# A hybrid decoder layer: depthwise conv with two time steps a column and blended halves, attention units begun one unit earlier and finished one unit later

## The chip, the cores and the metric

The kernel runs on the 8 cores of one Trainium2 chip. Each core computes 2048 of the 16384 positions, and no core talks to another. The metric is the time on the device of the slowest core, in microseconds; three runs were timed.

## The reference, cut to what matters

One mixer layer. The input is normed and projected to queries, keys, values, an attention gate, a GLU value, a GLU gate and a conv gate. Attention (16 heads of 64, 2 key heads, window 128, a sink per head) and the conv branch are computed side by side, gated, put next to each other and projected back.

```python
h = val * sigmoid(gate)                          # GLU, 1024 channels
h = depthwise_conv(h, w_dw, taps=31, causal) + b_dw
h = silu(layer_norm(h, ln_g, ln_b))              # over the 1024 channels
conv = (h @ w_pw + b_pw) * silu(g_conv)
attn = sliding_window_attention(q, k, v, sinks) * silu(g_attn)
y = concat([attn, conv]) @ w_out + b_out
x = x + rms_norm(y)
```

## The kernel before

A core works through two superblocks of 1024 positions, one after the other. In each, x is normed, transposed and projected to keys, values and queries; then come the attention gates (`L899`, 8 chunks of 128 channels in two halves of 512 positions), and then the stage that the change rewrites.

That stage is a loop over 8 channel chunks c. A pass of it, called a round here, has three GLU groups of up to 352 positions, each with 16 value matmuls (`L944`), 16 gate matmuls (`L954`), an eviction by ScalarE for either (`L947`, `L957`) and a product on VectorE (`L962`). Then the depthwise conv of chunk c-1 runs (`conv_taps`). The GLU output of a chunk goes to DRAM (`conv_store`) and comes back with four time shifts in four blocks of 32 partitions (`conv_shuffle`); a matmul of 128 by 32 diagonal weights (`L998`, the weights made by `L979`) sums four taps for 32 channels, and eight of these in four column blocks give 512 positions: 64 matmuls a chunk for both halves. ScalarE evicts with the bias (`L1005`) and squares (`L1014`); GpSimd adds up sums and squares over the chunks (`L1015`, `L1017`).

Between the groups stand calls of `tick()`, which advance 16 attention units (a key head and a block of 128 queries each) by steps: `att_s` (scores `L1030` into four PSUM banks, masked select `L1036`, max `L1044`, small operations `L1047` and `L1050`), then `att_e` inside the GLU groups (eight exps on ScalarE `L1057`, a small one `L1063`), `att_n` two ticks after the scores (denominator `L1068`, `L1070`, normalising on GpSimd `L1071`), `att_d` (a transposing DMA of the probabilities on SyncE's queue), `att_t` five ticks after the scores (two masked copies, `L1082`), `att_o` six after (value product `L1094`, gated eviction `L1099`). A unit's scores, exps and so on fall on every second tick, so two units pass in a round.

Each engine works through its own list in the order in which the program emits it; an instruction that waits holds all behind it on its engine. After the loop come the conv gates (`gconv`, `L1157`), the last conv chunk, the LayerNorm (`ln_chunk`: VectorE `L1211`, `L1214`, then Silu on ScalarE `L1217`, chunk after chunk between the conv gates), the pointwise matmuls (`L1245`, evicted by `L1250`) and the output projection (`L1276`).

Of the kernel before, what the change touches and what calls it, by code (L numbers as in the profile page):

```python
# [6 lines left out]
F32 = mybir.dt.float32  # L7
# [222 lines left out]
C_ID = 89  # L230
NCA = C_ID + 128
C_MCUR = NCA
C_MPREV = C_MCUR + 128
C_MSEL = C_MPREV + 128
C_MADD = C_MSEL + 128
C_WDW = C_MADD + 128
C_EYE4 = C_WDW + 8 * 32
NCP = C_EYE4 + 32

# [26 lines left out]
def build_program():  # L266
# [17 lines left out]
    with cx:  # L284
# [44 lines left out]
        cpb_ = own([NCP - NCA], F32, "cpb")  # L329
# [9 lines left out]
        tail = own([8, 32], BF16, "tail")  # L339
# [46 lines left out]
        scr = nc.dram_tensor("scr", [2, 128, HW], BF16, kind="Internal").ap()  # L386
# [36 lines left out]
        rs = mk(O_CV, [4, HW], BF16)  # L423
        hglu = [mk(O_CV + 8704 + i * 2560, [HW], BF16) for i in range(2)]
# [143 lines left out]
        def superblock(s):  # L568
# [136 lines left out]
            if s == 0:  # L705
# [46 lines left out]
                def f_N(n):  # L752
# [93 lines left out]
                def f_QR(n):  # L846
# [47 lines left out]
            for c in range(8):  # L894
                for t2 in range(2):
                    b = nbank()
                    c0 = xcol(s, 1) + t2 * 512
                    for k in range(16):
                        cx.op('pe', lambda e, k=k, b=b, c0=c0, c=c: e.matmul(  # L899
                            out=bank[b], lhsT=wga[c // 4].ap[:, k, (c % 4) * 128:(c % 4 + 1) * 128],  # L900
                            rhs=xv[:, k, c0:c0 + 512], start=(k == 0), stop=(k == 15)),
                            R=[wga[c // 4]] + xts[1 + 4 * t2:5 + 4 * t2], W=[BK[b]])
                    cx.op('act', lambda e, b=b, t2=t2, c=c: e.activation(
                        out=gateA[c].ap[:, t2 * 512:(t2 + 1) * 512], in_=bank[b], func=AF.Silu,
                        bias=cp[:, C_BGA + c:C_BGA + c + 1]), R=[BK[b], cpa], W=[gateA[c]])
                    drain()
                if c == 3:
                    wgl = [wload(w_in, 2304), None, None, None]
            wgl[1] = wload(w_in, 2304 + 512)
# [12 lines left out]
            rot["list"] = [0, 1, 3]  # L922
# [7 lines left out]
            def glu_group(c, gi):  # L930
                ue = 2 * c + gi // 2 if gi != 1 else None
# [28 lines left out]
                if ue is not None:  # L960
                    att_e(ue, 1)
                cx.op('dve', lambda e: e.scalar_tensor_tensor(  # L962
                    out=hg.ap[:, h0:h0 + n], in0=u.ap[:, 0:n], scalar=1.0, in1=v.ap[:, 0:n], op0=ALU.add, op1=ALU.mult),
                    R=[u, v], W=[hg])

            def glu_fin(c):
                hg = hglu[c % 2]
                if s == 0:
                    cx.op('dve', lambda e: e.tensor_scalar(
                        out=hg.ap[:, 0:32], in0=hg.ap[:, 0:32], scalar1=cp[:, C_FLAG:C_FLAG + 1], scalar2=None,  # L970
                        op0=ALU.mult), R=[hg, cpa], W=[hg])
                    cx.op('pool', lambda e: e.tensor_copy(out=tail.ap[:, c, :], in_=hg.ap[:, SUP:SUP + 32]),
# [542 lines left out]
```

How the kernel before makes its waits and increments, by code:

```python
            def run(e):  # L170
                for o in ops[eng_name]:
                    waits = o.waits
                    attach = None
                    if eng_name in ('dve', 'pool') and o.fn is not None and o.dma is None and waits:
                        attach = waits[-1]
                        waits = waits[:-1]
                    for d in waits:
                        if d[0] == 'eng':
                            e.wait_ge(esem[d[1]], ops[d[1]][d[2]].rank)
                        else:
                            e.wait_ge(d[1].sem, d[2])
                    if o.fn is None:
                        continue
                    ins = o.fn(e)
                    if attach is not None:
                        if attach[0] == 'eng':
                            ins._wait_ge(esem[attach[1]], ops[attach[1]][attach[2]].rank)
                        else:
                            ins._wait_ge(attach[1].sem, attach[2])
                    if o.dma is not None:
                        ins.then_inc(o.dma.sem, 16)
                    elif o.marked:
                        ins.then_inc(esem[eng_name], 1)
```

## Time and profile before

| what | value |
|---|---|
| runs | 1062.65, 1062.01, 1059.55 us; median 1062.01 |
| profiled execution | span 1058.9 us on the slowest core (1049.1 to 1058.9); no other time of it is shown |
| TensorE matmuls busy | 1007.3 us (95%) |
| VectorE, ScalarE, GpSimd busy | 545.9, 402.8, 215.1 us (52, 38, 20%) |
| superblock 1: gates until 168 us, GLU stage | 168.2 to 342.0 us, TensorE busy 163.50 |
| conv gates, LayerNorm, pointwise, then output | 342 to 433, 433 to 559 us |
| superblock 2: projections and gates, GLU stage | 559 to 684, 684.0 to 849.0 us |
| conv gates, LayerNorm, pointwise, then output | 849 to 940, 940 to 1059 us |

A busy share says how long an engine worked, not whether others waited for it; for that the chain of waits follows the work back from the last instruction to whatever released each step. The median of the runs is 3.1 us above the span of the profiled execution.

### The profile page before, as it was taken

How to read it: one execution, taken by the hardware profiler on the slowest of the kernel's cores; microseconds unless marked ns; L12 is line 12 of the kernel's file. 1: busy time of each engine (PE TensorE's matmuls, PEld its weight loads, DVE VectorE, ACT ScalarE, POOL GpSimd, SP SyncE). 2: the span in 40 equal slices, each digit the busy share in tenths (PEclk: the TensorE clock that was granted, in tenths of full speed). 3: DMA queues.
4: the chain of work that ended last, by engine and by line, in shares of the span. 5: the costliest groups of instructions: out<-in, count | busy, mean ns of one | idle time of the engine just before them, and what ended most of it. 6: DMA issues, size and time to landing. Idle time of an engine off the chain costs nothing.

```text
span 1058.9 us, 17240 instructions; the slowest of 8 cores (1049.1 to 1058.9 us)
## 1 busy us (share of the span) xinstructions
PE 1007.3 (95%) x6625; PEld 534.6 (50%) x6682; DVE 545.9 (52%) x921; ACT 402.8 (38%) x999; POOL 215.1 (20%) x216
## 2 busy tenths in 40 slices
PE   4899999898999999999999999989999899999996
PEld 2785445454555444445544644455566544444443
DVE  5475203576767294267545640146777638433334
ACT  4441123564565362045321221255665545302112
POOL 1180000244444400000000000013454450000000
PEclk9999999998999999999999999999999999999999
DMA  8968544598898889978597423376788976983435
GB/s 220 229 151 143 100 80 85 127 192 161 172 211 175 178 185 169 235 176 200 102 145 155 80 41 69 71 171 151 172 195 181 214 171 144 185 163 63 77 71 109
DMA packets 68402, 156.69 MB, mean 148 GB/s; under 512 B 45681, under 2 KB 46065, under 8 KB 57969
## 3 DMA queue, kind: packets, MB, share of 16 engines
q0 software_dynamic: 8928, 80.74, 43.6%
q1 hardware_dynamic: 59394, 74.85, 27.4%
q8 instruction: 54, 0.88, 0.3%
q14 instruction: 26, 0.21, 0.1%
HBM read 188.99 MB, written 36.83 MB: 213 GB/s over the span
## 4 chain that ended last, share of the span: by engine, by line
PE 68%; DVE 13%; ACT 7%; DMA 6%; issue 3%; POOL 2%; SPq 0%; ACTq 0%; DVEq 0%
PE psum L1276 19%; PE psum L899 10%; PE psum L1157 10%; PE psum L1245 5%; PE psum L668 5%; ACT arena L1057 5%; DMA arena<-arena 4%; PE psum L944 3%; PE psum L954 3%; DMA arena<-x_ext 2%; DVE arena L1044 2%; DVE psum L1036 2%; PE psum L664 2%; PE psum L651 2%; DVE arena L1082 2%
## 5 line engine op out<-in xcount | busy, mean ns | idle before, releaser
L1276 PE MATMUL psum<-arena 128*128 128x512 bf16 x939 | 207.2, 379 | 1.1
L1276 PEld LDWEIGHTS psum<-arena 128*128 128x128 bf16 x960 | 93.6, 98 | 111.4
L944 PE MATMUL psum<-arena 128*128 128x352 bf16 (+1 forms) x768 | 125.6, 318 | 0.0
L954 PE MATMUL psum<-arena 128*128 128x352 bf16 (+1 forms) x768 | 120.7, 310 | 0.0
L1057 ACT ACTIVATE arena<-psum,arena 128x128 f32<-128x128 f32 x256 | 94.0, 367 | 55.4 <-DVE arena L1047 37.3
L1157 PE MATMUL psum<-arena 128*128 128x512 bf16 x498 | 110.1, 379 | 1.2 <-issue 0.5
L899 PE MATMUL psum<-arena 128*128 128x512 bf16 x502 | 110.5, 379 | 0.5
L944 PEld LDWEIGHTS psum<-arena 128*128 128x128 bf16 x768 | 74.2, 100 | 44.6 <-issue 7.1
L1036 DVE COPY_PREDICATED psum<-arena,psum 128x1024 f32<-128x1024 uint16 x32 | 38.7, 1210 | 109.6 <-PE psum L1030 109.6
L954 PEld LDWEIGHTS psum<-arena 128*128 128x128 bf16 x768 | 75.1, 98 | 37.7
L1294 ACT ACTIVATE arena<-arena 128x2048 bf16<-128x2048 f32 x15 | 28.6, 1909 | 152.2 <-DVE arena L1279 152.2
L1071 POOL TENSOR_TENSOR arena<-arena 128x1024 bf16<-128x1024 f32 x32 | 60.5, 1890 | 119.4 <-DVE arena L1070 119.4
L1157 PEld LDWEIGHTS psum<-arena 128*128 128x128 bf16 x512 | 49.8, 98 | 61.4 <-issue 2.4
L1279 DVE TENSOR_TENSOR arena<-psum,arena 128x512 f32<-128x512 f32 x60 | 41.3, 689 | 76.2 <-PE psum L1276 66.8
L899 PEld LDWEIGHTS psum<-arena 128*128 128x128 bf16 x512 | 50.0, 98 | 59.9
L962 DVE SCALAR_TENSOR_TENSOR arena<-arena 128x352 bf16<-128x352 f32 (+1 forms) x48 | 24.9, 520 | 101.0 <-ACT arena L957 101.0
L152 POOL DMA_DIRECT2D arena<-w_in x33 | 18.6, 570 | 230.0 <-PE psum L899 108.8
L998 PE MATMUL psum<-arena 128*32 128x512 bf16 x1024 | 58.4, 379 | 0.0
L668 PE MATMUL psum<-arena 128*128 128x512 bf16 x249 | 56.2, 379 | 1.4 <-ACT arena L828 0.8
L1245 PE MATMUL psum<-arena 128*128 128x512 bf16 x252 | 55.4, 379 | 0.2
L947 ACT ACTIVATE arena<-psum,arena 128x352 f32<-128x352 f32 (+1 forms) x48 | 26.1, 545 | 76.5 <-PE psum L944 74.3
L527 ACT ACTIVATE arena<-arena 128x2048 bf16<-128x2048 f32 x17 | 32.5, 1912 | 57.8 <-DMA arena<-x_ext 57.8
(143 smaller groups left out, 1265.8 us busy)
## 6 DMA issues: line engine op xcount, KB each, us to landing
arena<-w_in POOLq DMA_DIRECT2D x12, 2048.0 KB, 15.8
arena<-x_ext SPq DMA_DIRECT2D x18, 1024.0 KB, 12.2
arena<-w_in POOLq DMA_DIRECT2D x15, 1024.0 KB, 10.3
out<-arena POOLq DMA_DIRECT2D x15, 1024.0 KB, 8.2
arena<-w_out POOLq DMA_DIRECT2D x6, 2048.0 KB, 19.7
scr<-arena SPq DMA_DIRECT2D x16, 264.0 KB, 3.0
arena<-scr SPq DMA_DIRECT2D x16, 264.0 KB, 4.1
arena<-scr SPq DMA_DIRECT2D x16, 263.8 KB, 5.6
```

Source lines behind the costliest of these rows:

```text
L668: cx.op('pe', lambda e, k=k: e.matmul(out=bank[b], lhsT=xv[:, k, c0:c0 + 128], rhs=wq.ap[:, k, :], start=(k == 0), stop=(k == 15)), R=[wq, ...
L899: cx.op('pe', lambda e, k=k, b=b, c0=c0, c=c: e.matmul(out=bank[b], lhsT=wga[c // 4].ap[:, k, (c % 4) * 128:(c % 4 + 1) * 128], rhs=xv[:, ...
L944: cx.op('pe', lambda e, k=k: e.matmul(out=bank[bv][:, 0:n], lhsT=wbuf.ap[:, k, o:o + 128], rhs=xv[:, k, st:st + n], start=(k == 0), stop=( ...
L954: cx.op('pe', lambda e, k=k: e.matmul(out=bank[bg][:, 0:n], lhsT=wbuf.ap[:, k, o + 128:o + 256], rhs=xv[:, k, st:st + n], start=(k == 0), ...
L998: cx.op('pe', lambda e, m=m, g=g, o=o: e.matmul(out=bank[by][32 * g:32 * (g + 1), :], lhsT=dg.ap[:, m, g, :], rhs=rs.ap[:, g, o:o + 512], ...
L1036: cx.op('dve', lambda e: e.copy_predicated(out=SV[:, :, 0, :], mask=msel_u.unsqueeze(1).broadcast_to([128, 8, 128]), data=SV[:, :, 1, :]), ...
L1057: cx.op('act', lambda e, h=h: e.activation(out=eu.ap[:, h, :], in_=SV[:, h, 0, :], func=AF.Exp, scale=0.125, bias=st["nm"].ap[:, h:h + 1], ...
L1071: cx.op('pool', lambda e: e.tensor_tensor(out=pu.ap, in0=eu.ap, in1=st["rden"].ap.unsqueeze(2).broadcast_to([128, 8, 128]), op=ALU.mult), ...
L1157: cx.op('pe', lambda e, k=k, b=b, c0=c0: e.matmul(out=bank[b], lhsT=wgc[c // 4].ap[:, k, (c % 4) * 128:(c % 4 + 1) * 128], rhs=xv[:, k, c0 ...
L1245: cx.op('pe', lambda e, k=k, b=b, t2=t2, c2=c2: e.matmul(out=bank[b], lhsT=wpw[c2 // 4].ap[:, k, (c2 % 4) * 128:(c2 % 4 + 1) * 128], rhs=z ...
L1276: cx.op('pe', lambda e, k=k: e.matmul(out=bank[b], lhsT=MIX.ap[:, k, j * 128:(j + 1) * 128], rhs=wo[n][k][0].ap[:, wo[n][k][1], :], start= ...
L1279: cx.op('dve', lambda e: e.tensor_tensor(out=y.ap[:, n * 512:(n + 1) * 512], in0=bank[b], in1=bout.ap[:, n * 512:(n + 1) * 512], op=ALU.ad ...
```

## The change

*Conv.* The GLU product writes its 1024 positions split into even and odd ones (`hglu` becomes two planes). The shuffle puts eight time shifts into eight blocks of 16 partitions, with 16 channels each. One matmul then takes eight shifts of 16 channels and makes an even and an odd output step for them in its 32 columns, so that a matmul yields two time steps a column. A chunk takes 32 matmuls in two groups (`conv_mm`, h = 0 and 1). In the PSUM bank of either group, half of the rows belong to even and half to odd steps; with masks of ones and zeros, ScalarE evicts the first bank into both outputs and VectorE adds the second bank (two blends a chunk). The odd output then has its channel halves of 16 swapped; constants for it are swapped as well, and after the LayerNorm a `stream_shuffle` on VectorE swaps the odd half back. The pointwise eviction puts even and odd positions back in order. The weights are made by GpSimd. The squares and sums of chunk c are taken in round c+2, behind its first GLU group.

*Attention.* Unit 0's scores run before the last two gate groups; its exps, and unit 1's scores, before the first GLU group. Each GLU group holds the exps of a unit one later than before. Masked copies and value product come seven and eight ticks after the scores, with three transposed buffers for two.

*Constants.* The band masks come by a converting DMA on GpSimd's queue; the rope tables are emitted behind the copies of the gain.

```diff
 def glu_group(c, gi):
-    ue = 2 * c + gi // 2 if gi != 1 else None
+    ue = 2 * c + gi // 2 + 1 if gi != 1 and 2 * c + gi // 2 < 15 else None
...
-        out=hg.ap[:, h0:h0 + n], in0=u.ap[:, 0:n], scalar=1.0, in1=v.ap[:, 0:n], op0=ALU.add, op1=ALU.mult),
+        out=hg.ap[:, :, h0 // 2:(h0 + n) // 2], in0=u.ap[:, 0:n].rearrange("p (t b) -> p b t", b=2),
+        scalar=1.0, in1=v.ap[:, 0:n].rearrange("p (t b) -> p b t", b=2), op0=ALU.add, op1=ALU.mult),
...
 def make_diag(c):
-    cx.op('dve', lambda e: e.tensor_tensor(
+    cx.op('pool', lambda e: e.tensor_tensor(
...
 def conv_shuffle(c):
-    for i in range(4):
-        cx.dma('sp', rs.ap[32 * i:32 * (i + 1), :, 0:HW - i],
-               scr[c % 2].rearrange("(g p) n -> p g n", p=32)[:, :, i:HW], s_rs, R=[scr_t[c % 2]], W=[rs], group=True)
+    for i in range(8):
+        cx.dma('sp', rs.ap[16 * i:16 * (i + 1), :, 0:NSH - 3],
+               scr[c % 2].rearrange("(g p) b n -> p g b n", p=16)[:, :, i % 2, i // 2:i // 2 + NSH - 3],
+               s_rs, R=[scr_t[c % 2]], W=[rs], group=True)
+def conv_mm(c, h):
+    dg = diag[c % 2]
+    by = nbank()
+    for m in range(4):
+        for q in range(4):
+            cx.op('pe', lambda e, m=m, q=q: e.matmul(
+                out=bank[by][32 * q:32 * (q + 1), :], lhsT=dg.ap[:, 2 * q + h, m, :],
+                rhs=rs.ap[:, 2 * q + h, 1 + 4 * m:513 + 4 * m], start=(m == 0), stop=(m == 3),
+                tile_position=(0, 32 * q)), R=[dg, rs], W=[BK[by]])
+    return by
+def conv_taps(c):
+    bx = conv_mm(c, 0)
+    for p in range(2):
+        cx.op('act', lambda e, ysl=ysl, p=p, cb=cb: e.activation(
+            out=ysl.ap, in_=bank[bx], func=AF.Identity, scale=half(p, 0), bias=cp[:, cb + c:cb + c + 1]),
+            R=[BK[bx], cpa], W=[ysl])
+    bz = conv_mm(c, 1)
+    for p in range(2):
+        cx.op('dve', lambda e, ysl=ysl, p=p: e.scalar_tensor_tensor(
+            out=ysl.ap, in0=bank[bz], scalar=half(p, 1), in1=ysl.ap, op0=ALU.mult, op1=ALU.add),
+            R=[BK[bz], cpa, ysl], W=[ysl])
+def conv_sums(c):
...
...
 def tick():
-    for lag_, f in ((6, att_o), (5, att_t), (2, att_n), (0, att_s)):
+    for lag_, f in ((8, att_o), (7, att_t), (2, att_n), (0, att_s)):
...
+for c in range(8):
+    for t2 in range(2):
+        if c == 7 and t2 == 0:
+            tick()
+        gate_group(c, t2)
...
+att_e(0, 0)
+att_e(0, 1)
+tick()
 tick()
 for c in range(8):
     glu_group(c, 0)
+    if c > 1:
+        conv_sums(c - 2)
     tick()
     glu_group(c, 1)
...
     make_diag(c)
     if c > 0:
-        conv_taps(c - 1, 0)
-        conv_taps(c - 1, 1)
+        conv_taps(c - 1)
     conv_shuffle(c)
     tick()
-    att_d(2 * c + 1)
+    if c < 7:
+        att_d(2 * c + 2)
...
 def ln_chunk(c):
+    if t2:
+        cx.op('dve', lambda e, zsl=zsl: e.stream_shuffle(
+            out=zsl.bitcast(F32), in_=zsl.bitcast(F32), mask=SWAP), R=[zT[c]], W=[zT[c]])
```

## Rows read from the trace of the kernel before

**Rows 1.** Busy time by stage (core, window, then engines): second superblock's GLU stage.

```profile
684.00:849.00 165.00, 157.31 (x1452) 93.64 (x1454) 110.24 (x167) 97.56 (x346) 64.17 (x52) 0.99 0.80 179
```

**Rows 2.** Chain of waits, 744 to 770 us: shares by line, and one piece.

```profile
by line: ACT arena L1057 19.1%; DVE arena L1044 14.3%; DVE psum L1036 13.1%; DVE arena L979 8.7%; issue 8.7%; DVE arena L1047 8.6%; DVE arena L1099 6.9%; DVE arena L1082 5.0%; DVE arena L1068 4.7%; ACT arena L957 4.0%; DVE arena L962 3.9%; 
...
756.18 0.60 DVE arena L1099
```

**Rows 3.** Timeline of a round (start, duration, engine, line), 744 to 768 us.

```profile
744.44 0.61 PE L1030 MATMUL psum<-arena 64*128 64x256 bf16 x8
...
755.07 0.55 ACT L957 ACTIVATE arena<-psum,arena 128x352 f32<-128x352 f32 x1
...
757.01 1.21 DVE L1036 COPY_PREDICATED psum<-arena,psum 128x1024 f32<-128x1024 uint16 x1
...
759.82 0.37 ACT L1057 ACTIVATE arena<-psum,arena 128x128 f32<-128x128 f32 x1 [1.12 <-DVE arena L1047]
...
764.25 0.20 ACT L1063 ACTIVATE arena<-arena 128x8 f32<-128x8 f32 x1
...
764.68 0.61 PE L1030 MATMUL psum<-arena 64*128 64x256 bf16 x8
...
766.64 1.21 DVE L1036 COPY_PREDICATED psum<-arena,psum 128x1024 f32<-128x1024 uint16 x1
```

**Rows 4.** Same timeline: GpSimd, and L1047 with and without it.

```profile
747.42 1.26 POOL L1015 TENSOR_TENSOR arena<-arena 128x512 f32<-128x512 f32 x1
...
748.91 1.02 DVE L1047 SCALAR_TENSOR_TENSOR arena<-arena 128x8 f32<-128x8 f32 x1
...
749.87 1.90 POOL L1071 TENSOR_TENSOR arena<-arena 128x1024 bf16<-128x1024 f32 x1
...
759.51 0.17 DVE L1047 SCALAR_TENSOR_TENSOR arena<-arena 128x8 f32<-128x8 f32 x1
```

**Rows 5.** Groups by line over the whole span: busy, mean ns.

```profile
L998 PE MATMUL psum<-arena 128*32 128x512 bf16 x1024 | 58.4, 379 | 0.0
...
L1250 DVE SCALAR_TENSOR_TENSOR arena<-psum,arena 128x512 bf16<-128x512 f32 x32 | 24.0, 750 | 42.9 <-PE psum L1245 42.9
...
L1014 ACT ACTIVATE arena<-arena 128x512 f32<-128x512 f32 x28 | 17.7, 631 | 3.1 <-ACT arena L1005 0.4
...
L797 DVE TENSOR_TENSOR arena<-psum,arena 128x256 f32<-128x256 f32 x9 | 3.8, 420 | 8.7 <-PE psum L790 8.7
```

**Rows 6.** TensorE and ScalarE timelines: where the GLU stages begin and end.

```profile
168.12 0.50 PE L1030 MATMUL psum<-arena 64*128 64x256 bf16 x5
...
173.62 1.28 ACT L1057 ACT_TABLE_LOAD   x1 [0.93 <-DVE arena L1047]
...
342.18 3.19 PE L1157 MATMUL psum<-arena 128*128 128x512 bf16 x14 [0.16 <-ACT arena L1005]
...
683.03 0.50 PE L1030 MATMUL psum<-arena 64*128 64x256 bf16 x5
...
848.95 3.40 PE L1157 MATMUL psum<-arena 128*128 128x512 bf16 x15 [0.16 <-issue]
```

**Rows 7.** Timelines near 255 us: a late mask, the matmuls after it, SyncE's queue.

```profile
253.15 0.62 PE L1094 MATMUL psum<-arena 128*32 128x512 bf16 x4 [2.83 <-DVE arena L1082]
...
255.59 1.73 SPq L152 DMA_DIRECT2D arena<-scr  x4
...
256.34 4.31 PE L944 MATMUL psum<-arena 128*128 128x352 bf16 x16
```

**Rows 8.** Timeline of LayerNorm's end, 372 to 442 us.

```profile
389.37 0.69 DVE L1214 TENSOR_TENSOR arena<-arena 128x512 f32<-128x512 f32 x1
...
390.22 0.81 ACT L1217 ACTIVATE arena<-arena 128x512 bf16<-128x512 f32 x1 [0.57 <-DVE arena L1214]
...
400.00 0.69 DVE L1214 TENSOR_TENSOR arena<-arena 128x512 f32<-128x512 f32 x1
...
405.51 27.79 PE L1245 MATMUL psum<-arena 128*128 128x512 bf16 x126
```

More of the change, by code:

```diff
@@ L229 @@
 C_INVF = 81
-C_ID = 89
+C_LO = 89
+C_BDW1 = 91
+C_LNG1 = 99
+C_LNB1 = 107
+C_ID = 115
 NCA = C_ID + 128
[L232 to L235, printed above, removed]
+C_MADD = NCA
 C_WDW = C_MADD + 128
-C_EYE4 = C_WDW + 8 * 32
-NCP = C_EYE4 + 32
+C_EYE = C_WDW + 8 * 64
+NCB = C_EYE + 16
+C_MCUR = NCB
+NCP = C_MCUR + 384
+NSH = HW // 2
+SWAP = [(i + 16) % 32 for i in range(32)]
 class Buf:
@@ L328, in build_program @@
         cpa = own([NCA], F32, "cpa")
-        cpb_ = own([NCP - NCA], F32, "cpb")
+        cpb_ = own([NCB - NCA], F32, "cpb")
         cst_bf = own([3, 128], BF16, "cst")
@@ L892, in superblock, with gate_group @@
             wga[1] = wload(w_in, 1792)
[L894 to L909, printed above, removed]
+            def gate_group(c, t2):
+                b = nbank()
+                c0 = xcol(s, 1) + t2 * 512
+                for k in range(16):
+                    cx.op('pe', lambda e, k=k: e.matmul(
+                        out=bank[b], lhsT=wga[c // 4].ap[:, k, (c % 4) * 128:(c % 4 + 1) * 128],
+                        rhs=xv[:, k, c0:c0 + 512], start=(k == 0), stop=(k == 15)),
+                        R=[wga[c // 4]] + xts[1 + 4 * t2:5 + 4 * t2], W=[BK[b]])
+                cx.op('act', lambda e: e.activation(
+                    out=gateA[c].ap[:, t2 * 512:(t2 + 1) * 512], in_=bank[b], func=AF.Silu,
+                    bias=cp[:, C_BGA + c:C_BGA + c + 1]), R=[BK[b], cpa], W=[gateA[c]])
+                drain()
             eb = [mk(O_AT + i * 4096, [8, 128], F32) for i in range(2)]
@@ new lines, in conv_sums @@
+            def conv_sums(c):
+                for p in range(2):
+                    ysl = yT[c][p]
+                    yss = ysum[p]
+                    qss = qsum[p]
+                    if c == 0:
+                        cx.op('pool', lambda e, yss=yss, ysl=ysl: e.tensor_copy(out=yss.ap, in_=ysl.ap), R=[ysl], W=[yss] + mixhi)
+                        cx.op('act', lambda e, qss=qss, ysl=ysl: e.activation(out=qss.ap, in_=ysl.ap, func=AF.Square),
+                              R=[ysl], W=[qss] + mixhi)
+                    else:
+                        sb_ = sq[p]
+                        cx.op('act', lambda e, sb_=sb_, ysl=ysl: e.activation(out=sb_.ap, in_=ysl.ap, func=AF.Square),
+                              R=[ysl], W=[sb_])
+                        cx.op('pool', lambda e, yss=yss, ysl=ysl: e.tensor_tensor(out=yss.ap, in0=yss.ap, in1=ysl.ap, op=ALU.add),
+                              R=[ysl, yss], W=[yss])
+                        cx.op('pool', lambda e, qss=qss, sb_=sb_: e.tensor_tensor(out=qss.ap, in0=qss.ap, in1=sb_.ap, op=ALU.add),
+                              R=[sb_, qss], W=[qss])
```

123 lines of the change are left out of this document (62 added, 61 removed).

## The prediction

> **What bounds the kernel now.** I read the stage table first, then the chain of waits inside one round, then the timeline of that round. By busy time TensorE looks like the limit: in the GLU-and-attention stage of the second superblock it works 157.3 of 165.0 us [rows 1]. The change halves TensorE work there, so the question is whether TensorE sets the pace. The chain of waits over a round and a bit [rows 2] has no TensorE piece among its leaders: it runs through ScalarE's exps (L1057), VectorE's max, select and small operations (L1044, L1036, L1047), the weights builder (L979), the eviction of the value product (L1099), and back to ScalarE.
>
> The timeline shows why [rows 3]. The scores of all units use the same four PSUM banks, so unit u+1's scores follow unit u's last exp, and its select L1036 follows on VectorE whatever stands ahead of it in VectorE's order. A round holds two units. First half: the small exp that ends a unit starts at 764.25, the next select at 766.64, 2.39 us later; in between VectorE runs L979, L1099 and L1068. Second half: the gate eviction L957 at 755.07, which stands behind the exps, leads through the GLU product and L1099 to the select at 757.01. From there 2.81 us to the first exp (759.82) and 4.43 us of exps to 764.25. These links touch each other without a wait on TensorE. So the round of 20.24 us (scores at 744.44 and 764.68) is a ring of ScalarE and VectorE, and TensorE's own 20 us happen to match it.
>
> **The change, part by part.**
>
> *Conv matmuls.* 1024 of them take 58.4 us of TensorE [rows 5], 3.65 us for each of 16 channel chunks; the new ones have the same shape, 32 for 64. That takes off 1.8 us a chunk. In the rounds TensorE isn't the limit, so it counts only for the chunk after the loop, where conv stands between two gate groups: 2 x 1.8 = **-3.6 us**.
>
> *First half of a round.* L979 leaves VectorE (to GpSimd, where its nearest row is L1071, 1.9 us [rows 4], into a gap ahead of the next unit's normalising). Two blends come, and they wait: for ScalarE's two evictions, which stand behind the exps. From the end of the exps: 0.10, one eviction 0.75, two blends (L1250 has their form, 0.75, less 0.08 of overlap: 0.67 each), L1099 0.60 [rows 2], then 0.31 for the small operations: 3.10 for 2.39, +0.7 us. Bounds: +0.0 if blends cost what L979 did and the eviction overlaps, +1.0 if the second eviction holds the second blend.
>
> *Second half.* The two squares (L1014, 0.63; 0.53 each when back to back) ran while VectorE was busy with the select; now they stand in ScalarE's order between a unit's exps and the evictions of the next GLU group, on the ring: +1.06 us. Bounds: 1.0 to 1.3.
>
> *GpSimd's sums.* L1047 takes 0.17 us alone and 1.02 while GpSimd works through sums and L1071 [rows 4]: a small VectorE operation waits for the GpSimd operation in flight. Now: in the first half L1071 goes first and one sum follows, busy until 0.17 + 1.89 + 1.26 = 3.3 us after the select starts; L1047 is due at 2.5 and loses 0.65 for today's 0.85: -0.2. In the second half three sums start 0.8 us after the exps, then a weight load's issue (0.57) and L1071, until 7.0; L1047 is due at 6.1 and loses 0.95, where today it loses nothing. Bounds of both together: -0.85 to +1.8. I take +0.75, the sum of the two.
>
> Round: 20.24 + 0.7 + 1.06 + 0.75 = **22.7 us**.
>
> The Trainium skill (GPSIMD Engine Reference, section 8, Key points) says that GpSimd contends with VectorE instructions that have two SBUF inputs. By that rule the GLU product L962, which has two, would also be held by the second sum, 0.8 us a round, and rounds would take 23.5; no row shows L962 under a GpSimd operation, so this is a rival below.
>
> *Stage entry.* Unit 0's scores now run ahead of the last gate groups, but its exps and unit 1's scores stand ahead of the first GLU group. From the time the scores start today: scores 0.54, the last gate eviction 0.9, table load 1.28 [rows 6], exps 4.43, scores of unit 1 0.7: TensorE sits still some 6.5 us. After a gap it restarts slowly: past a 2.83 us wait the 16 matmuls of a GLU half took 4.31 us [rows 7], where the pace of a round leaves 2.4. So 4.0 for the first GLU matmuls, 0.55 eviction, 4.43 exps: unit 1 is done after 16.8 us.
>
> *Stage sum.* Units 2 to 5 take two rounds without sums, the first held by the slow GLU groups: 20.3 + 22.0 (worked with the same links). Units 6 to 15: one round without sums on GpSimd's side (20.24 + 0.5 + 1.06 = 21.8) and four of 22.7: 112.6. Unit 15 now ends in the first group of the last chunk, so a value product 0.6, a GLU group pair 4.8, conv 1.8 and a masked pair with its product 1.5 follow: 8.7. Sum 180.4 us. Today it is 848.95 - 683.03 = 165.9 and 342.18 - 168.12 = 174.1 [rows 6]. The first superblock's 8 us more are transposing DMAs that come late (2.83 us of TensorE's time in one place [rows 7]); masks and product two ticks later take that wait away, and I give the change all of it. The first superblock has one more masked add on the ring (1.23 us): 181.6. So **+14.5 and +7.5 us**.
>
> *LayerNorm.* The shuffle of the odd half stands in VectorE's order behind a Silu of ScalarE. Today the last product of a chunk starts at 389.37, its Silu at 390.22 (0.81 long), and VectorE goes on 0.62 after 389.37 [rows 8]. Now it stands until 0.85 + 0.81 + 0.07 = 1.73, so 1.11 us are lost, and the shuffle's own time comes on top: no row has one; for 256 words a partition the bounds are the 0.17 of the smallest operations [rows 4] and the 0.69 of a product of 512 [rows 8]; nearest is L797 with 256 words, 0.42 [rows 5], 0.35 as a step. 1.46 a chunk. The last chunk's product, today at 400.00, comes 0.4 (table load met by the first wait) + 7 x 1.48 later, 410.8; its shuffle ends at 410.8 + 1.73 + 0.42 = 412.9. The pointwise matmuls start at 405.51 and need chunk 7 at 407.0: 5.9 us of stall and an estimated 1.0 of slow restart (0 to 1.9 by rows 7), where today 4.7 us of slack hide the chain. **+13.8 us** for two superblocks; 10 to 20 by the shuffle's bounds and the restart's.
>
> The Trainium skill (VectorE: DVE Perf Modes, the perf-mode tier table) gives STREAM_SHUFFLE 2400 ns for 2048 elements; 256 would be an estimated 0.3 us, and the stall 5.1 for 5.9.
>
> *Nothing:* masks by DMA and the smaller constants (far ahead of use), the rope tables behind the gain copies (the same VectorE work stands ahead of the first norm), the strided product L1250 (0.75 under 1.7 us of matmuls; 0 to 2 us in all if that cover went). On SyncE's queue four conv shuffles issue in 1.73 us [rows 7]; eight take some 3.5, and behind them wait one unit's transpose and a copy of x. The conv data have a round to land and the transpose now more than that before its masks, so this too counts nothing; without the slack it is 1.8 a round.
>
> Sum: 14.5 + 7.5 + 13.8 - 3.6 = +32.2 on the profiled execution's span of 1058.9, 1091; the median of the runs, 1062.0, is 3.1 above the span: **1094 us**.
>
> **Rivals.**
> (a) *Faster: TensorE sets the pace.* For it: 95% busy in rows 1. Against it: rows 2. If the ring came under TensorE's 18.5 us, all 16 chunks would give 1.8 (-29), the late DMAs 8, the entry would cost 2 x 2.9, and with Silus and shuffles hidden it is 1031; with the LayerNorm stall 1045. It decides from a round of 18.5 us down.
> (b) *Slower by half:* GpSimd's operations meet nothing on VectorE (-0.85 in the first half, nothing in the second), rounds of 21.2: 1081, and with a 0.17 us shuffle and no slow restart 1076.
> (c) *Slower still:* L962 held too, or the slow restart after each TensorE gap of 3 us (one a round now) reaching the ring: 23.5 us a round, 1101 to 1106.
> (d) *No change:* both added waits found hidden, entry and late DMAs cancelling: 1062.
>
> **How the numbers follow.** Forecast 0.55 (own range 1086 to 1100), (b) 0.20, (c) 0.13, (a) 0.08, (d) 0.04. The range 1072 to 1108 leaves out (a), (d) and a little at each end. 0.3% is about what can be told from no change: faster 0.08, within 0.04, slower 0.88.
>
> **What would show it.** Conv near 29 us in all. Rounds near 22.7, with TensorE idle in one piece of some 3 us ahead of each conv's value product. The blend's wait on ScalarE, the squares directly behind the exps, L1047's counterpart near 1 us in both halves. One TensorE wait of 6 us at each stage entry, and one at the head of the pointwise matmuls on the shuffle; no late transposes. It is wrong if the rounds are under 20 us, or if the pointwise matmuls start without a wait.

## The result, and the profile after

The changed kernel takes 1137.2 us (median of four runs, 1136.15 to 1179.47) beside 1061.0 for the kernel before on the same chip: ratio 1.0719, 95% interval 1.0700 to 1.0737. In some executions the cores of one die show a lower granted clock and take longer (1179.47 here); ratios leave these out, and for e5, e7 and e8 the spans of the cores above 0.95 are given (1124 to 1136 us for the changed kernel, median 1131). The forecast was 1094 with a range of 1072 to 1108: the direction holds, but +32 us were forecast and +76 came, more than any rival had. The profiled execution has a span of 1135.7 us (core 6), 76.8 more than before. By TensorE's timeline the difference lies here:

| stretch | before | after | difference | forecast |
|---|---|---|---|---|
| start to the first gates' end | 168.2 | 170.4 | +2.3 | 0 |
| GLU stage, superblock 1 | 174.0 | 198.8 | +24.8 | +7.5 |
| GLU stage, superblock 2 | 165.9 | 195.1 | +29.2 | +14.5 |
| conv gates to pointwise, both | 126.7 | 125.8 | -0.9 | -3.6 |
| pointwise matmuls, both | 55.6 | 70.9 | +15.3 | +13.8 |
| output of 1 to gates' end of 2 | 249.8 | 256.1 | +6.3 | 0 |

The stage table (core, window, busy time of PE, PEld, DVE, ACT and POOL, granted clock, DMA share, GB/s) for superblock 2's GLU stage, against [rows 1]; then one round of the changed kernel, and one of before:

```profile
724.40:919.50 195.10, 158.79 (x1225) 91.33 (x1226) 112.52 (x170) 99.13 (x348) 80.85 (x61) 0.90 0.85 150
...
824.80:849.40 24.60, 20.46 (x166) 11.73 (x164) 15.65 (x23) 12.51 (x44) 12.04 (x9) 0.91 0.91 162
```

```profile
784.90:805.10 20.20, 19.90 (x196) 11.91 (x192) 15.34 (x23) 12.52 (x45) 9.92 (x8) 1.00 0.87 199
```

TensorE has 15% fewer instructions in the round and is busy for longer (20.46 for 19.90 us): its granted clock is 0.91 for 1.00. The clock is low in pieces; in this one it is mostly at the lower of its two levels, 1.2 GHz (0.60 of the full 2.4 GHz):

```profile
825.80:829.90 4.10, 4.10 (x19) 2.27 (x18) 3.92 (x7) 0.00 (x0) 3.12 (x2) 0.60 0.99 142
```

The timeline of that round shows what stands ahead of it (start, length, engine, line; in brackets the idle time ahead and who ended it):

```profile
821.67 1.92 POOL L981 TENSOR_TENSOR arena<-arena 128x1024 bf16<-128x1024 f32 x1
821.68 2.46 DVE L1106 TENSOR_TENSOR arena<-arena 128x1024 bf16<-128x1024 bf16 x1
821.79 0.40 PE L1118 MATMUL psum<-arena 128*32 128x512 bf16 x4 [3.59 <-DVE arena L1106]
...
824.29 0.62 PE L1118 MATMUL psum<-arena 128*32 128x512 bf16 x4 [2.09 <-DVE arena L1106]
...
825.80 4.16 PE L945 MATMUL psum<-arena 128*128 128x352 bf16 x16
...
825.98 0.15 DVE L1092 TENSOR_TENSOR arena<-arena 128x8 f32<-128x8 f32 x1
...
828.37 1.26 POOL L1039 TENSOR_TENSOR arena<-arena 128x512 f32<-128x512 f32 x1
828.78 0.87 DVE L1071 SCALAR_TENSOR_TENSOR arena<-arena 128x8 f32<-128x8 f32 x1
...
829.80 2.55 PE L955 MATMUL psum<-arena 128*128 128x352 bf16 x16
...
833.16 0.53 DVE L963 SCALAR_TENSOR_TENSOR arena<-arena 128x352 bf16<-128x352 f32 x1 [3.31 <-ACT arena L958]
...
833.61 1.41 DVE L1106 TENSOR_TENSOR arena<-arena 128x1024 bf16<-128x1024 bf16 x2
...
835.05 1.14 ACT L1037 ACTIVATE arena<-arena 128x512 f32<-128x512 f32 x2
835.75 1.27 POOL L1041 TENSOR_TENSOR arena<-arena 128x512 f32<-128x512 f32 x1 [6.12 <-ACT arena L1037]
...
837.60 0.61 PE L1054 MATMUL psum<-arena 64*128 64x256 bf16 x8
837.80 0.83 DVE L963 SCALAR_TENSOR_TENSOR arena<-arena 128x352 bf16<-128x352 f32 x1 [2.78 <-ACT arena L958]
...
839.16 0.63 DVE L1092 TENSOR_TENSOR arena<-arena 128x8 f32<-128x8 f32 x1
839.71 0.57 POOL L152 DMA_DIRECT2D arena<-w_in  x1
...
845.31 0.49 DVE L963 SCALAR_TENSOR_TENSOR arena<-arena 128x320 bf16<-128x320 f32 x1 [2.51 <-ACT arena L958]
845.72 3.18 DVE L1106 TENSOR_TENSOR arena<-arena 128x1024 bf16<-128x1024 bf16 x2
...
846.43 1.92 POOL L981 TENSOR_TENSOR arena<-arena 128x1024 bf16<-128x1024 f32 x1
846.55 0.40 PE L1118 MATMUL psum<-arena 128*32 128x512 bf16 x4 [2.04 <-DVE arena L1106]
847.18 0.20 ACT L1087 ACTIVATE arena<-arena 128x8 f32<-128x8 f32 x1
...
849.05 0.40 PE L1118 MATMUL psum<-arena 128*32 128x512 bf16 x4 [2.09 <-DVE arena L1106]
849.38 0.89 PE L1054 MATMUL psum<-arena 64*128 64x256 bf16 x8
```

Read it from the second half's end. The masked copies (L1106) stand in VectorE's order behind the GLU product L963, which waits for a gate eviction in the middle of ScalarE's exps. Then the diagonal (L981, on GpSimd now) starts between the two copies, and the pair takes 3.18 us; the pair of the first half, with no L981 beside it, took 1.41. So the second half of the value product waits 2.09 us, and the scores stand behind it on TensorE: they start at 849.38, though the last small exp (L1087) ended at 847.4. This round begins behind such a pair too: TensorE has been idle twice, 3.59 and 2.09 us ahead of 824.29, and its next 16 GLU matmuls take 4.16 us where the following 16 take 2.55. The first half of a round is 12.4 us or more (12.8 here) for 10.7 before, the second some 11.8 for 9.5; before, TensorE's waits on the masks were 10.6 us in all, now 54.2 (TensorE's waits: us in total, times, longest):

```profile
PE psum L1118 <- DVE arena L1106: 54.2, 28, 3.6
PE psum L1054 <- ACT arena L1081: 15.1, 7, 3.3
PE psum L1291 <- DVE arena L1265: 11.3, 4, 3.7
```

The Trainium skill (SBUF — State Buffer, "SBUF: two separate sides") says that the port pair shared by VectorE and GpSimd goes for a whole instruction to the one that starts first, also against a VectorE operation with two SBUF inputs, and that the other stands still. The trace agrees: L981 starts 0.01 us before the second copy and takes 1.92 us, and the pair is 1.77 us longer with it than without.

LayerNorm's end, with the shuffle L1265 behind the Silu L1260, answers to [rows 8]:

```profile
980.03 0.01 DVE L1265 LOAD_MASK_SELECT arena<-arena  x1 [1.00 <-ACT arena L1260]
...
984.10 0.43 DVE L1265 STREAM_SHUFFLE arena<-arena 128x256 f32<-128x256 f32 x1
984.68 0.38 PE L1291 MATMUL psum<-arena 128*128 128x512 bf16 x1 [1.93 <-DVE arena L1265]
...
988.75 11.49 PE L1291 MATMUL psum<-arena 128*128 128x512 bf16 x43 [3.70 <-DVE arena L1265]
```

A chunk takes 4.07 us there (980.03 to 984.10) for 2.65 before; the matmuls wait 5.6 us and run slowly at first.

### The profile page after: what moved, and what is told of

It reads as the page before. It is cut to its first block, busy times and chain, and to the rows that moved or that the text cites. A ratio compares the mean times of both kernels' runs of the same rounds, so it can differ in the third digit from the quotient of the medians.

```text
span 1135.7 us, 16433 instructions; the slowest of 8 cores (1126.7 to 1135.7 us)
## 1 busy us (share of the span) xinstructions
PE 1016.7 (90%) x6170; PEld 529.3 (47%) x6170; DVE 564.4 (50%) x968; ACT 403.7 (36%) x999; POOL 241.8 (21%) x233
## 4 chain that ended last, share of the span: by engine, by line
PE 61%; DVE 17%; ACT 9%; DMA 8%; issue 3%; POOL 2%; SPq 0%; ACTq 0%; DVEq 0%; POOLq 0%
PE psum L1322 16%; PE psum L904 10%; PE psum L945 9%; PE psum L955 6%; PE psum L672 5%; PE psum L1197 4%; ACT arena L1081 4%; DMA arena<-x_ext 4%; DVE arena L1106 4%; DMA arena<-w_out 3%; PE psum L1291 2%; PE psum L668 2%; DVE arena L1255 2%; DVE arena L1252 2%; DMA arena<-w_in 2%
## 5 line engine op out<-in xcount | busy, mean ns | idle before, releaser
L1322 PE MATMUL psum<-arena 128*128 128x512 bf16 x960 | 210.2, 381 | 0.0
L1322 PEld LDWEIGHTS psum<-arena 128*128 128x128 bf16 x960 | 94.1, 98 | 112.4 <-issue 1.8
L945 PE MATMUL psum<-arena 128*128 128x352 bf16 (+1 forms) x768 | 144.6, 350 | 0.0
L955 PE MATMUL psum<-arena 128*128 128x352 bf16 (+1 forms) x768 | 121.3, 311 | 0.0
L1197 PE MATMUL psum<-arena 128*128 128x512 bf16 x512 | 112.7, 382 | 0.8 <-ACT arena L1016 0.8
L904 PE MATMUL psum<-arena 128*128 128x512 bf16 x512 | 111.3, 379 | 0.0
L945 PEld LDWEIGHTS psum<-arena 128*128 128x128 bf16 x768 | 80.8, 109 | 58.7 <-issue 9.6
L963 DVE SCALAR_TENSOR_TENSOR arena<-arena 128x352 bf16<-128x352 f32 (+1 forms) x48 | 28.7, 599 | 143.7 <-ACT arena L958 143.7
L955 PEld LDWEIGHTS psum<-arena 128*128 128x128 bf16 x768 | 75.5, 98 | 38.6
L1340 ACT ACTIVATE arena<-arena 128x2048 bf16<-128x2048 f32 x15 | 28.6, 1909 | 153.0 <-DVE arena L1325 153.0
L1197 PEld LDWEIGHTS psum<-arena 128*128 128x128 bf16 x512 | 50.1, 98 | 63.4 <-issue 5.2
L904 PEld LDWEIGHTS psum<-arena 128*128 128x128 bf16 x512 | 49.9, 98 | 59.9 <-issue 0.4
L1106 DVE TENSOR_TENSOR arena<-arena 128x1024 bf16<-128x1024 bf16 x64 | 72.3, 1129 | 1.1
L1118 PE MATMUL psum<-arena 128*32 128x512 bf16 x256 | 23.8, 408 | 54.2 <-DVE arena L1106 54.2
L1291 PE MATMUL psum<-arena 128*128 128x512 bf16 x256 | 59.6, 395 | 11.3 <-DVE arena L1265 11.3
L672 PE MATMUL psum<-arena 128*128 128x512 bf16 x256 | 56.9, 379 | 1.1 <-ACT arena L832 0.8
## 6 DMA issues: line engine op xcount, KB each, us to landing
arena<-x_ext SPq DMA_DIRECT2D x18, 1024.0 KB, 12.8
```

The costliest lines, as they stand in the source:

```text
L672: cx.op('pe', lambda e, k=k: e.matmul(out=bank[b], lhsT=xv[:, k, c0:c0 + 128], rhs=wq.ap[:, k, :], start=(k == 0), stop=(k == 15)), R=[wq, ...
L904: cx.op('pe', lambda e, k=k: e.matmul(out=bank[b], lhsT=wga[c // 4].ap[:, k, (c % 4) * 128:(c % 4 + 1) * 128], rhs=xv[:, k, c0:c0 + 512], ...
L945: cx.op('pe', lambda e, k=k: e.matmul(out=bank[bv][:, 0:n], lhsT=wbuf.ap[:, k, o:o + 128], rhs=xv[:, k, st:st + n], start=(k == 0), stop=( ...
L955: cx.op('pe', lambda e, k=k: e.matmul(out=bank[bg][:, 0:n], lhsT=wbuf.ap[:, k, o + 128:o + 256], rhs=xv[:, k, st:st + n], start=(k == 0), ...
L1106: cx.op('dve', lambda e, o_=o_, m=m: e.tensor_tensor(out=o_.ap, in0=pc.ap, in1=m.unsqueeze(1).broadcast_to([128, 8, 128]), op=ALU.mult), R ...
L1197: cx.op('pe', lambda e, k=k, b=b, c0=c0: e.matmul(out=bank[b], lhsT=wgc[c // 4].ap[:, k, (c % 4) * 128:(c % 4 + 1) * 128], rhs=xv[:, k, c0 ...
```

## The experiments

Ratios are to the kernel before on the same chip, with 95% intervals; different experiments ran on different chips. The diffs are cut to what matters, and words in them stand for the code left out. "Rounds" is the mean of five rounds of superblock 2 on the profiled core, scores to scores, once the stage's entry is over: 20.1 us before (from 715.2), 24.2 in the changed kernel (from 765.1).

**Which part?** e1 is the new conv with the attention of before, e2 the new attention with the conv of before.

```diff
# e1, on the changed kernel
-  ue = 2 * c + gi // 2 + 1 ...;  lags 8 and 7;  tick(), att_e(0, .) around the last gates
+  ue = 2 * c + gi // 2;          lags 6 and 5;  one tick() ahead of the loop
# e2, on the kernel before: the reverse
```

> The new conv (halves, blends, GpSimd's diagonals, LayerNorm's shuffle), with the attention units, their lags, the gate loop and the transposes as in the kernel before. Theory (the GLU stage is a ring of ScalarE and VectorE, and the conv's own side work is what lengthens it): most of the 76 us stay. LayerNorm's shuffles 14 us, and of some 54 us in the two GLU stages about 35 to 45 from the conv's blends, sums and diagonals; some 1110 to 1125. Rival (the attention's shift by one unit and its later masks and value product lengthen the rounds): the conv alone saves TensorE's 28 us in part and costs the shuffles' 14: 1050 to 1075.

> The attention's shift alone (scores begun ahead of the last gate groups, exps of the unit after, lags 8 and 7, three buffers), with the conv of the kernel before. Theory: the ring is as long as before, only the two stage entries cost TensorE's wait of some 6.5 us each: 1065 to 1078. Rival (the shift lengthens the rounds): 1100 to 1115.

e1: 1.0608 [1.0581, 1.0636], rounds 24.0. e2: 1.0139 [1.0091, 1.0187], rounds 20.0 to 20.2 but for one that waits 7 us for a conv shuffle. Both came out at the top of what the theory had, or up to 4 us above it (e1 1124 to 1129 us, e2 1073 to 1081): the loss is the conv's, and the attention's shift costs its entries and no round.

**Is TensorE the pace?** e4 runs every conv matmul group twice.

```diff
-  for m in range(4):
+  for m in [0, 1, 2, 3] * 2:
```

> The changed kernel with each conv matmul group run twice (the same sums written again), so that TensorE's conv takes the 58 us of before. Theory (ring): the matmuls fill time in which TensorE waits; but the second half's end lies ahead of the blends, so a part is seen: 1130 to 1150. Rival (TensorE sets the pace of the rounds): all of 28 us, 1163 to 1168.

1.0703 [1.0685, 1.0720]: 28 us more of TensorE's work (conv matmuls 58.4 us for 30.7) cost nothing, and its round is as long:

```profile
800.10:824.20 24.10, 21.57 (x196) 12.22 (x192) 15.93 (x24) 12.68 (x44) 12.06 (x9) 0.92 1.00 152
```

**LayerNorm.** e6 puts the shuffle two chunks later in VectorE's order.

```diff
 def ln_chunk(c):
+    if c > 1: ln_shuf(c - 2)          # at its head; ln_shuf(6), (7) after the last
-    if t2: stream_shuffle(zsl)
```

> The changed kernel with LayerNorm's shuffle of a chunk put two chunks later in VectorE's order, so that it doesn't wait there for ScalarE's Silu. Theory: a chunk takes 2.65 us plus the shuffle's 0.44 in place of 4.07, the last chunk is ready ahead of the pointwise matmuls, and their waits (5.6 us) and slow start (some 1.5 us) go in both superblocks: 1121 to 1126. Rival (the waits there are of another cause, or the matmuls are slow anyway): 1134 to 1140.

1.0588 [1.0527, 1.0650]; the pointwise matmuls take 27.80 us in both superblocks, as before. That is 14 us.

**The diagonal, the squares, the blends.** e3 builds the diagonal on VectorE at its old place; e5 has squares and sums directly behind the blends; e7 is e3 with diagonal and blends behind the next unit's select and maximum.

```diff
# e3
-  cx.op('pool', lambda e: e.tensor_tensor(out=dg.ap...
+  cx.op('dve', lambda e: e.tensor_tensor(out=dg.ap...
# e5
   conv_taps(c - 1)
+  conv_sums(c - 1)                    # and not conv_sums(c - 2) a group later
# e7
-  make_diag(c);  conv_taps(c - 1);  conv_shuffle(c);  tick()
+  conv_taps(c - 1) without blends;  conv_shuffle(c);  tick();  conv_blend(c - 1);  make_diag(c)
```

> The changed kernel with the diagonals built on VectorE again, at the same place of the program. Theory (the diagonal on GpSimd stretches the pair of masked copies beside it from 1.4 to 3.2 us, and the blends and the next scores wait for these): the second half of the value product waits no more, a round loses 1.8 us and gains VectorE's diagonal of about 1 us: 0.5 to 1.2 us a round, 1105 to 1125. Rival (the waits in the GLU stage are TensorE's slow restarts or ScalarE's, not the diagonal): 1133 to 1145.

> The changed kernel with squares and sums of a chunk directly behind its blends (before: two chunks later in the program, between the first group of a round and its tick). Theory (ring of ScalarE and VectorE): the squares leave the stretch between the exps of the first half and the evictions of group 1 (1.14 us a round), and GpSimd's sums leave the GLU product and the unit's denominators beside them (some 1.4 us): 1.5 to 2.5 us a round in 14 rounds, less what the sums hold elsewhere: 1092 to 1115. Rival (what TensorE loses behind its waits, in slow matmuls, sets the rounds): 1130 to 1140.

> The changed kernel with the diagonal on VectorE, and this and the blends put behind the next unit's select and maximum in VectorE's order (kernel e3 had the diagonal on VectorE ahead of them). Theory (ring): the second half's stretch from the last exp to the select loses the wait for the blends and the diagonal, some 1.2 to 1.8 us a round against e3's: 1105 to 1120. Rival (rounds set by TensorE's slow restarts): 1130 to 1140.

e3: 1.0677 [1.0652, 1.0702], a miss in time. The pair of masks is back at 1.41 us and the rounds are 22.7, the stages 7.0 and 10.5 us shorter, but most of the time comes back behind them: the conv gates wait for their weights.

```profile
PE psum L1197 <- DMA arena<-w_in: 11.1, 2, 6.4
```

e5's fastest execution took 1137.9 us, but its cores above 0.95 span 1110 to 1125 (median 1117), some 14 less than the changed kernel's, and its rounds are 23.1 on such a core: the second half fell to 11.0 (the squares' 1.1 us less some), the first stayed at 12.4 in most rounds, for L981 is still between the masks. So this edit gave back about as much as e6. e7's ratio is 1.0942 [1.0858, 1.1025], but at least half of the cores behind it were at 0.93 to 0.94; those above 0.95 span 1120 to 1130 us (median 1125), some 6 less than the changed kernel's, so it is not shown to be slower. Its rounds are the most telling: of the five, three take 20.0 to 20.7 us and two take 28 (much the same on core 7, whose clock was 0.96). Its timeline at the start of a long one, with the first scores of the round ahead (782.40), and GpSimd's issue of the next weights in that round:

```profile
782.40 0.61 PE L1059 MATMUL psum<-arena 64*128 64x256 bf16 x8
...
802.30 0.40 PE L1123 MATMUL psum<-arena 128*32 128x512 bf16 x4 [2.19 <-DVE arena L1111]
803.02 0.40 PE L1123 MATMUL psum<-arena 128*32 128x512 bf16 x4 [0.33 <-DVE arena L1111]
...
803.90 1.37 PE L945 MATMUL psum<-arena 128*128 128x352 bf16 x8
809.66 2.50 PE L945 MATMUL psum<-arena 128*128 128x352 bf16 x8 [4.40 <-DMA arena<-w_in]
```

```profile
795.45 0.58 POOL L152 DMA_DIRECT2D arena<-w_in  x1
```

The order is mended (no hold between the masks, the next matmuls at full speed, 8 in 1.37 us), and now the second half of a GLU weight lands 4.4 us late. The mean of the five rounds is 23.4. That raised a second theory: the eight shuffles make the transfers a limit of their own, at about 23 us a round.

There is a rival that none of the runs below takes out. GpSimd issues the weights, behind the sums in its order, and the sums now wait for the squares (L1041 above). In the kernel before, the issue comes 7.3 us after a round's first scores (784.9):

```profile
792.18 0.58 POOL L152 DMA_DIRECT2D arena<-w_in  x1
```

It comes 14.9 us after them in the changed kernel (839.71), 13.1 in e7, 14.4 in e11 and 13.1 in e17, and 7.0 in e5, where the sums stand early. From issue to landing the load takes 9.4 us before and 14.1 in e7, so it is late for both reasons; issued 7.3 us into that round it would have landed at an estimated 803.8 (782.4 + 7.3 + 14.1), ahead of the matmuls that were due at 805.3. No run joins e7's order with e5's early sums.

**What the transfers cost.** e9 and e12 store the GLU output so that a shuffle reads 16 rows of 8.4 KB; e10 gives the kernel before short rows (1 KB), e14 gives it narrow transfers (16 partitions).

```diff
# e9, on the changed kernel (e12: the same on e8)
-  scr [2, 128, 2, NSH];  one store;    rs[16i:16i+16, :, 0:525] <- scr rows of 525
+  scr [2, 2, 16, 8, NSH];  8 stores;   rs[16i:16i+16] <- scr rows of 8 * 528 - 3
# e10, e14, on the kernel before: each of the four shuffles in two
+  for a, b in ((0, HW // 2), (HW // 2, HW - i)):  rs[32i:32i+32, :, a:b]
+  for a in (0, 16):  rs[32i+a:32i+a+16, :, 0:HW-i]
```

> The changed kernel with the GLU output stored to DRAM by tap row and group, so that each of the eight shuffles reads 16 long rows (8.4 KB) in place of 128 of 1 KB. Theory (two limits stand behind each other: a round of 24.2 us is set by the late masks and TensorE's slow matmuls behind them; the DMA engines' work in a round, share 0.94 times 24.2 us = 23 us against 0.84 times 20.2 = 17 us before, would only bind below 23): the DMA share falls under 0.8, the time little: 1115 to 1140. Rival (DMA sets the rounds as they are): 1085 to 1105.

> The kernel before with each of its four shuffles cut into two DMAs of rows of 1 KB in place of 2.1 KB (the same bytes, twice the packets, as in the changed kernel), and nothing else. Theory (short packets cost the DMA engines time, and 23 us of it in a round bind): the DMA share of a round near 1, rounds of 22 to 24 us in place of 20.2, 1085 to 1115. Rival (the packets' size costs nothing that is seen): 1058 to 1066.

> The kernel before with each shuffle cut into two DMAs that write 16 partitions each in place of 32, with rows of 2.1 KB as before. Theory (the changed kernel's transfers are slow since each writes few partitions; short rows alone cost 0.7%): weights and shuffles land later, 1068 to 1090. Rival (the width costs nothing): 1058 to 1064.

e9: 1.0864 [1.0830, 1.0897], slower than the change; long rows, stored by eight transfers for one, don't help. e10: 1.0068 [1.0045, 1.0092], e14: 1.0082 [1.0060, 1.0104]. SyncE's queue in the pages of before, e10, e14 and the changed kernel (packets, MB, packet time as a share of 16 engines' span):

```profile
q1 hardware_dynamic: 59394, 74.85, 27.4%
```

```profile
q1 hardware_dynamic: 68610, 74.85, 29.4%
```

```profile
q1 hardware_dynamic: 60418, 74.85, 31.1%
```

```profile
q1 hardware_dynamic: 68610, 74.72, 31.0%
```

Times their spans (1058.9, 1078.5, 1067.8, 1135.7) that is 290, 317, 332 and 352 us: short rows add 27, few partitions 42, and the change, which has both, 62, or 3.9 a chunk, for the same bytes.

**Order and transfers apart.** e13 takes the copies of x to the output (1 MB a round) out of the changed kernel's rounds, into the gates' stage. e11 and e15 have the attention of before, e7's order and e6's LayerNorm, e11 with e9's rows, e15 with the copies moved; e17 is e15 without the copies (its output lacks the residual, and it does less than the kernel before).

```diff
# e13, e15 (e17: neither line)
-  cx.dma('sp', out_d[r0:r0 + 128, :], x_ext[...], s_cp, ...)      # end of each round
+  xcopy(n, c)                         # 8 of them behind gate groups of chunks 2 to 7
```

> The changed kernel with the copies of x to the output (1 MB in each round of the GLU stages) moved to the attention gates' stage ahead of it. Theory (the changed kernel's own rounds are set by the late masks and the slow matmuls behind them, the transfers only bind below 23 us): rounds stay at 24 us, 1125 to 1140. Rival (the transfers set them): rounds of 21 to 22.5 us, 1075 to 1110.

> The new conv with the attention and the gates of the kernel before, long rows in the shuffles, the diagonal on VectorE, this and the blends behind the next unit's select and maximum, LayerNorm's shuffle two chunks later. Theory (both limits gone: no held masks ahead of the value product, no slow restart, DMA not binding): rounds of 20 to 20.6 us, 1050 to 1068. Rival (the blends and the new conv cost their time wherever they stand): rounds of 22 us and more, 1090 or above.

> The new conv with the attention of the kernel before, diagonal on VectorE, this and the blends behind the next unit's select and maximum, LayerNorm's shuffle two chunks later, the shuffles as in the changed kernel, and the copies of x moved ahead of the GLU stage. Theory (both limits gone): no rounds that wait for weights, all at 20.0 to 20.8 us, 1050 to 1066. Rival (the transfers of the shuffles alone bind, or the waits have another cause): rounds of 22 us and more, above 1085.

> Kernel e15 (new conv, attention of the kernel before, diagonal on VectorE, this and the blends behind the next unit's select and maximum, LayerNorm's shuffle two chunks later) with the 15 copies of x to the output left out altogether, so the output lacks the residual. Theory (with the masks no longer held and the transfers relieved, the first half of a round is TensorE's as before, 10.7 us, the second the ring's, 9.5 to 10 us, so the shorter conv brings nothing): rounds of 20.2 to 21.5 us, 1058 to 1080. Rival (the conv's blends and shuffles cost the rounds 2 us and more in any order): above 1090.

| | transfers as in the change | relieved |
|---|---|---|
| order as in the change | rounds 24.2 (e1: 24.0) | 24.1 (e13) |
| order mended | 23.4 (e7), 24.9 (e11, long rows) | 21.5 (e15), 21.0 (e17) |

e13 was 1.1184 [1.1166, 1.1203] and e15 1.0671 [1.0639, 1.0703], both from one cause outside the rounds, which is in the edit: to pace the copies I had tied each to a gate tile, and the next eviction into that tile waited for the copy (ScalarE 102.5 us in 6 waits in e15; not SyncE's queue, as the later expectations have it). Their rounds answer the question as far as the copies go. Taking the copies out of the rounds alone gains nothing, mending the order alone turns into late weights (e11 1.0509 [1.0479, 1.0539], no better than e1 with LayerNorm's 14 us taken off), and both together give 1.0068 [1.0047, 1.0089], e17; there a load takes 9.8 us and lands in time though it is issued late. What is left (7 us, with the copies' work gone) is that a round is not shorter than before, 21.0 for 20.1. One round's window:

```profile
781.50:802.40 20.90, 18.41 (x166) 10.89 (x164) 15.30 (x24) 12.60 (x45) 10.15 (x9) 1.00 0.91 139
```

TensorE is busy for 18.4 of 20.9 us. The first half (four times 16 GLU matmuls) is 10.8 us without a wait of TensorE; the conv's saving lies in the second, where scores, select, maximum and exps take 10 in this order.

**Units at even distances.** e8 places the scores behind the group 1 value matmuls and between the two halves of the conv, with VectorE's select ahead of all that can wait; e16 moves the copies as e15 does; e18 stores a chunk right behind the unit's maximum and has GpSimd issue the copies, four in the gates' stage and four in rounds 0 and 1.

```diff
# e8, a round
+  g0 value, exps, g0 gate, squares, g1 value, tick(), g1 gate, exps, make_diag, g2 value, g2 gate,
+  conv half 0, tick(), conv half 1, blends, product, store, sums, shuffle
```

> The new conv in an order of its own: attention with the gates of the kernel before, each unit's scores at even distances of TensorE's work (behind the group 1 value matmuls, and between the two halves of the conv), VectorE's select ahead of everything that can wait (value product's eviction, masks, blends, GLU products, diagonal), squares and evictions in ScalarE's gap between two units, LayerNorm's shuffle two chunks later. Theory (ring of ScalarE and VectorE, its side work now off it; TensorE's 19 us a round bound): rounds of 19 to 20 us, 1030 to 1050. Rival (the conv's side work costs its time wherever it stands, by contention of GpSimd and VectorE or by TensorE's slow restarts): rounds of 22 us and more, 1080 or above.

> Kernel e8 (the new order) with the long rows in the shuffles. Theory (e8's rounds were bound by its transfers: TensorE waited 46 us for the shuffles and 20 us for weights): these waits go, rounds of 19 to 20.5 us, 1030 to 1058. Rival (e8's waits come from the order of the queue on SP, not from the packets): the waits on the shuffles stay, above 1090.

> Kernel e8 (the new order, scores at even distances) with the copies of x moved ahead of the GLU stage. Theory (its transposes and shuffles were queued behind the copies, the weights beside them): TensorE's waits for the shuffles go, rounds of 19 to 20.5 us, 1030 to 1055. Rival (the order of SP's queue alone makes the shuffles late): waits as in e8, above 1090.

> Kernel e16 (scores at even distances of TensorE's work) with the chunk's last GLU product and its store directly behind the unit's maximum in VectorE's order, and the copies of x issued by GpSimd, four in the gates' stage and four in the first two rounds. Theory (TensorE waited 3.9 to 7.3 us a round for shuffles that were stored late): the waits fall to under 3 us, rounds of 19 to 21 us, 1045 to 1075. Rival (the eight shuffles are too slow whenever they start): waits and slow matmuls behind them as before, above 1095.

Four misses in time: e8's cores above 0.95 span 1116 to 1140 us, much as the changed kernel's (its executions took 1176 to 1202); e12 1.1161 [1.1130, 1.1191], e16 1.0916 [1.0835, 1.0998], e18 1.0390 [1.0338, 1.0443]. In e8, e12 and e16 TensorE waits for shuffles in nearly every round (46.5 us in all on e8's core 1, 139 in e12, 51 in e16), since a chunk was stored some 8 us after the scores. e18 has that wait only where its copies run, in the first rounds (SyncE needs 30.6 us there to issue eight shuffles, 3.6 otherwise):

```profile
PE psum L1015 <- DMA arena<-scr: 73.0, 7, 35.1
```

and the rounds after these are the shortest of all, 18.7 to 20.7 us on the slowest core; core 7:

```profile
790.80:809.70 18.90, 18.21 (x164) 10.71 (x160) 15.15 (x25) 12.34 (x45) 9.45 (x8) 1.00 0.94 150
```

TensorE's only wait in it is 0.69 us for a weight:

```profile
794.76 6.13 PE L954 MATMUL psum<-arena 128*128 128x352 bf16 x40 [0.69 <-DMA arena<-w_in]
```

So TensorE sets the pace there, and only there does the conv's shorter work count. A version of e18 with its copies elsewhere was not tried, so that this conv can beat the kernel before is not shown.

## Why the prediction was wrong, step by step

*The ring, not TensorE.* Half right. e4 shows that TensorE's amount of work did not set the changed kernel's pace. But the first half of a round is TensorE's: 10.7 to 10.8 us in most rounds of before, e2, e10, e14 and e17, whichever conv it is, and some 12.4 where its first 16 matmuls are slow. The windows of the two halves in the kernel before say how close it was:

```profile
784.90:795.65 10.75, 10.75 (x84) 6.69 (x80) 9.04 (x11) 7.29 (x25) 7.43 (x6) 1.00 0.70 161
795.65:805.10 9.45, 9.15 (x116) 5.22 (x112) 6.30 (x12) 5.22 (x21) 2.49 (x2) 1.00 1.06 243
```

TensorE works through the whole first half and waits 0.3 us in the second, so there TensorE and the ring were near equal, and the links that "touch each other" did not leave TensorE out.

*"Into a gap ahead of the next unit's normalising": the step that failed first.* The weights builder on GpSimd was priced at nothing. It falls between the two masked copies, stretches them by 1.8 us and holds the value product's second half and the scores behind it. e3, which takes only this back, brings the rounds to 22.7 us, by chance the forecast's figure, and the two stages down by 17.5 of the 32.0 us that they had lost beyond the forecast. The 2.09 us wait is 0.33 in e3 and e7; a wait of up to 3.4 us ahead of it stays in e3, and slow matmuls behind it in most rounds.

*The slow restart.* It was counted at the stage entry and in the pointwise matmuls, and left to a rival with 0.13 for the rounds. It came in seven of the eight rounds of superblock 2: the first 16 matmuls took 3.5 to 4.9 us for 2.55.

*First half +0.7, GpSimd's sums.* The blends are in no one's way where TensorE sets the half (e17: 10.8). L1071 took 0.87 us in the first half, near the 0.82 forecast; in the second it was the GLU product (0.83 for 0.53) and the denominator (0.63 for 0.15) that a sum held, much the same sum at another place. So the GLU product was held, as rival (c) had it, by 0.3 us for its 0.8. That the sums also push back the weights' issue behind them was in the working and priced at nothing.

*Squares +1.06.* Near: e5, which moves the sums as well, took 0.8 us off the second half.

*Round 22.7.* Three of the rounds from 811.3 to 885.9 average 24.9. By the stage sum, unit 1 was done 2.6 us later than forecast, units 2 to 5 took 3.3 more, the next round 21.9 for 21.8, and from there to the conv gates 108.2 for 99.5: together the 14.7 us that superblock 2 lost beyond its 14.5. Superblock 1 lost 17.3 beyond its 7.5: it is 3.7 us longer than superblock 2 where 1.2 were forecast, so the 8 us credited to late transposes came back only in part.

*Stage entry.* TensorE's waits on exps and small exps are 17.5 us in all for 6.5 before, 5.5 more a superblock for a forecast 6.5.

*LayerNorm.* Right, in place and size: 4.07 us a chunk for a forecast 4.1, +15.3 for +13.8; the shuffle takes 0.44 us, near the 0.42 chosen and above the 0.3 estimated beside it.

*Conv after the loop, -3.6.* -0.9: the gates behind it wait 0.8 for the conv's eviction, and in superblock 1 the first 26 gate matmuls, behind a late mask, take 6.99 us for 5.79 in superblock 2; 0.7 us are not placed.

*"This too counts nothing" (eight shuffles on SyncE's queue).* Not contradicted in the changed kernel, whose rounds stay at 24.1 with the copies gone (e13). With the order mended, weights land late; how much of that is the shuffles' and how much the later issue stays open.

*Not settled:* the 6.3 us between the superblocks. That stretch is 250 to 256 us in kernels that don't touch it (e14 251.2, e10 255.6).

## What to carry to other kernels

Work moved to an idle engine is priced by what runs beside it at that moment, and a free slot of GpSimd next to a VectorE pair on the path is not free. Where a round has halves with different limits, a saving counts only in the half that its engine sets; spread the work before expecting the gain. And check whether the weights have room for a shorter round, in their transfer and in the place of their issue: here the order of VectorE's work hid that they came barely in time.

## What the runs showed that was not expected

- TensorE after 3.6 and 2.1 us of idle time ran 16 matmuls in 4.16 us; after 2.2 and 0.3 us (e7) it ran at full speed. Between these it went either way: after 1.39 and 2.10 us in the changed kernel (800.22) it took 2.56 us, after 1.27 and 2.09 in e5 (core 5, 828.69) 4.24.
- Splitting transfers by destination partitions cost more packet time (+42 us) than halving their rows (+27), and 8.4 KB rows read for 16 partitions (e9: 31.9% of a 1155.4 us span, 369 us) cost no less than 1 KB rows (352 us in the changed kernel).
- Two transposes behind a 1 MB copy on SyncE's queue held it 13.75 us in e8 (core 1); one right behind four shuffles took 1.27 in the kernel before (792.30).

```profile
787.08 13.75 SPq L152 DMA_TRANSPOSE arena<-arena  x2
```
